# Dealing the scan's steps out over the first 66 units of a block in place of all 76 (hybrid encoder trunk, 8 cores)

## The chip, the cores and the metric

One Trainium2 chip, all 8 cores. Each core computes one of the 8 sequences of the batch, all with the same program and no exchange between them. The metric is the device time in microseconds of the slowest core, as a median over runs; a change counts as faster or slower beyond 2%.

## The reference, cut to what matters

Two layers over x of shape (8, 2048, 1024). Each layer is a mixer, an output projection, a residual and a SwiGLU feed-forward part. Layer 0's mixer is an S5 scan beside an SSD scan, layer 1's is retention beside gated linear attention (GLA).

```python
for layer in range(DEPTH):
    hn = rmsnorm(h, norm_mix_g[layer])
    proj = hn @ in_w                       # combined input projection
    ...                                    # layer 0: S5 and SSD, layer 1: retention and GLA
    mix = jnp.concatenate([y_a, y_b], axis=-1) @ out_w
    h = h + mix
    hn = rmsnorm(h, norm_ffn_g[layer])
    h = h + (jax.nn.silu(hn @ w_gate) * (hn @ w_up)) @ w_down
return rmsnorm(h, final_norm_g)
```

SSD, retention and GLA are chunked: a chunk gives its output from its own scores and from a state carried over from the chunk before.

## The kernel before

A core holds the transposed activations hT (1024 features on 128 partitions by 8 tiles, 2048 tokens) in SBUF and works on four blocks of 512 tokens. Each layer ends in a stage in which two streams are woven into one program on all five engines (`weave`): stream 0 is the mixer's scan (`ssd_stream` in layer 0, `attention_stream` in layer 1), stream 1 the dense work (`f_stream`). The change touches only the order in which these two are woven.

**Stream 1** has units. A block is a row of 16 output-product units ("out", L1351), 4 "gap" units (in which the last 4 down products of the block before are done, if that block is in the set `deferred`), 44 gate/up units ("gu", 8 matmuls of 128x512, L1374) and 12 or 16 down units ("dn", 11 matmuls, L1329). That is 76 units, or 80 for a block outside `deferred`; layer 0 defers blocks 0 to 2, layer 1 blocks 0 and 1. VectorE turns every second gu unit into an activation tile (L1430, here called a gate), after ScalarE's SiLU (L1407), and adds the out and dn products to hT (L1422, L1435). The products go through three PSUM banks, so a gu unit waits for the gate two units back. GpSimd loads every unit's weights 7 units ahead into a ring of 8 slots (L1301), float32 in DRAM and bf16 in SBUF. Only the first 32 gu units of layer 1 come from a bf16 copy (`b_gu`).

**Stream 0** has steps: 10 per chunk of 128 tokens in layer 0, 5 per chunk and head family in layer 1, so 40 steps per block in both. A step k of an iteration i holds one small piece on each engine. In layer 0: PE's decay products (L1577, L1579; k 0, 1, 3, 5) with ScalarE's exponentials (L1637; k 1, 2, 4, 6), score products (L1586, k 6), outputs (L1614, L1617; k 2, 4), VectorE's x_Y (L1678 to L1701), x_RH (L1662), x_sc (L1721, k 9) and x_yb (L1688, k 4), which is the mixer's output for the projection. In layer 1: scores (L2440, k 0), mask (L2516, k 1), outputs (L2454, L2456, k 1), state products (L2463, k 2), gating a_fin (L2550, k 2), state update (L2526) and transposes (L2476, k 3), statistics (L2534 to L2542) and the output a_yc (L2557), both k 4. The scores of an iteration wait for the a_yc of the step right before them, as both use one PSUM bank. SyncE loads a chunk's Q, K, Ks and V (L2408 to L2411) as soon as the state products of two chunks back are done, and the Gs behind them (L2418).

A block's first out unit waits for the last output of that block's chunks (`mix_ready`). `plan_of` writes out the order: one entry 1 per unit, and behind it as many 0 as there are steps to be done by then. `first` is the number of steps that must stand ahead of a block; the last of them is the very step that holds the x_yb or a_yc for which the block's first out unit waits. 4 steps lie in the first 20 units, the others are spread over the units that follow:

```python
want = first + (head * s // 20 if s < 20 else head + (s - 19) * (span - head) // (per - 20))
plan += [0] * (want - done)
```

Every engine runs its own instructions in this order, and waits only on semaphores.

Of the kernel before, what the change touches and what calls it, by code (L numbers as in the profile page):

```python
# [1195 lines left out]
def evenly(n_a, n_b):  # L1196

    return [w for _, w in sorted([((i + 0.5) / n_a, 0) for i in range(n_a)] + [((i + 0.5) / n_b, 1) for i in range(n_b)])]


def plan_of(n_mix, mix_of_block, deferred, lead=0):

    plan, done = [], 0
    for b in range(NB):
        per = len(f_order(deferred)[0][b])
        first = mix_of_block[b]
        if b == 0 and lead:
            plan += evenly(first, lead)
            done = first
        plan += [0] * (first - done)  # L1210
        done = first
        last = mix_of_block[b + 1] if b + 1 < NB else n_mix
        span = last - first
        head = min(4, span)
        for s in range(per):
            plan.append(1)
            want = first + (head * s // 20 if s < 20 else head + (s - 19) * (span - head) // (per - 20))
            plan += [0] * (want - done)
            done = want
    plan += [0] * (n_mix - done)  # L1220
    return plan
# [20 lines left out]
def f_order(deferred):  # L1242

    steps, start, adds, n, a = [], {}, {}, 0, 0
    for b in range(NB):
        late = [(b - 1, i) for i in range(12, 16)] if b - 1 in deferred else []
        row = [("out", b, i) for i in range(16)] + [("gap", b, j) for j in range(4)] + [("gu", b, m) for m in range(2 * FT)]
        row += [("dn", b, i) for i in range(12 if b in deferred else 16)]
        steps.append(row)
        for kind, _, i in row:  # L1250
            if kind == "gap":
                if late:
                    start["dn", late[i][0], late[i][1]] = n
                    n += 1
            else:
                start[kind, b, i] = n
                n += 1
        for dt_ in range(8):
            adds["out", b, dt_] = a + dt_
        a += 8  # L1260
        for dt_ in [6, 7] if late else []:
            adds["dn", b - 1, dt_] = a
            a += 1
        for dt_ in range(6 if b in deferred else 8):
            adds["dn", b, dt_] = a
            a += 1
    return steps, start, adds
# [487 lines left out]
def mixer0_ffn0(C):  # L1755
# [19 lines left out]
    def mix_load(b, u):  # L1775
# [5 lines left out]
        if u == 20 and b + 1 < NB:  # L1781
# [4 lines left out]
    ffn_ = f_stream(C, 0, 12, "p_out0", mix_k, mix_ready, mix_load, f_buffers(C), C.psums("f_ps", 3, [128, 512], F32),  # L1786
                    lambda: None, lambda b: nc.vector.wait_ge(*h_in[b].at(0)), {0, 1, 2})
    plan = plan_of((NT + 2) * 10, [(4 * b + 5) * 10 + 5 for b in range(NB)], {0, 1, 2})
    last = sum(len(row) for row in f_order({0, 1, 2})[0][:NB - 1])
    after = [last + 25 + n * 38 // 26 for n in range(26)] + [last + 68]  # L1790
# [880 lines left out]
def mixer1_ffn1(C, vg, mem):  # L2671
# [28 lines left out]
    def dense(eng):  # L2700
# [5 lines left out]
        return run  # L2706

    plan = plan_of((2 * NT + 3) * 5, [(8 * b + 10) * 5 for b in range(NB)], {0, 1}, 64)
    last = 64 + sum(len(row) for row in f_order({0, 1})[0][:NB - 1])
    after = [last + i * 16 // 24 for i in range(24)] + [last + 18] + [last + 22 + i * 3 // 2 for i in range(24)]  # L2710
# [71 lines left out]
```

## Time and profile before

| | |
|---|---|
| time, median of 3 runs | 2302.69 us (2299.67 to 2611.31) |
| the profiled execution's own time | 2302.59 us |
| its span on core 0, the slowest | 2301.1 us |
| spans of all cores | 2276.1 to 2301.1 us |
| PE / DVE / ACT / POOL busy | 87% / 50% / 36% / 31% |
| layer 0's woven stage (core 0) | from 513 us to about 1151 us |
| layer 1's woven stage (core 0) | from 1604 us to the end |

The span is the time from the first to the last instruction of the slowest core; 1.5 us of the profiled execution's time lie outside it. That execution is within 0.1 us of the median, so that differences of its span can be put against the median. The chain that ended last is TensorE's for 72% of the span: what counts is a wait of TensorE.

### The profile page before, as it was taken

The numbers are of one execution on the slowest core, as the hardware profiler recorded it, in microseconds if no ns is written. First come the engines' busy times: TensorE is split into PE (matmuls) and PEld (weight loads), VectorE is DVE, ScalarE is ACT, GpSimd is POOL, SyncE is SP. The second block draws the span as 40 slices with busy tenths as digits, with TensorE's granted clock in tenths as the row PEclk, the third lists the DMA queues.
The fourth block names the chain that finished last, engine by engine and source line by source line (L and its number), as shares of the span: only waits on it lengthen the run. The fifth ranks groups of instructions, "written<-read, shape, count | busy, mean of one in ns | idle before, by whom it ended". The sixth has DMA issues, their size and how long they took to land.

```text
span 2301.1 us, 35493 instructions; the slowest of 8 cores (2276.1 to 2301.1 us)
## 1 busy us (share of the span) xinstructions
PE 1994.9 (87%) x11428; PEld 936.1 (41%) x11428; DVE 1155.1 (50%) x1685; ACT 822.5 (36%) x1247; POOL 717.6 (31%) x1029
## 2 busy tenths in 40 slices
PE   4777778449999999999969999798998996999997
PEld 1533443113444444444424444344454453454343
DVE  8667787665537545521184233244454453353342
ACT  4145556324614615313121344343331331231411
POOL 7011001354534534422104200122353452453231
PEclk9789899559999999999989999899999998999999
DMA  7334334448899999889763642555679678779596
GB/s 182 52 63 79 72 82 117 120 102 148 146 172 160 146 175 151 139 135 145 124 126 96 138 110 72 139 142 144 155 171 172 168 177 151 160 170 145 118 226 142
DMA packets 232146, 312.51 MB, mean 136 GB/s; under 512 B 80080, under 2 KB 143632, under 8 KB 230048
## 3 DMA queue, kind: packets, MB, share of 16 engines
q0 software_dynamic: 89328, 196.71, 50.7%
q1 hardware_dynamic: 142640, 113.53, 16.8%
q8 instruction: 99, 1.62, 0.3%
q14 instruction: 79, 0.65, 0.1%
HBM read 421.24 MB, written 60.42 MB: 209 GB/s over the span
## 4 chain that ended last, share of the span: by engine, by line
PE 72%; DVE 11%; DMA 5%; issue 5%; ACT 4%; SPq 1%; POOL 1%; POOLq 0%; DVEq 0%; ACTq 0%; PEldq 0%
PE f_ps L1374 13%; PE l_ps L1374 12%; PE l_ps L1926 8%; PE f_ps L1329 7%; PE l_ps L1329 7%; PE l_ps L1351 5%; PE f_ps L1351 4%; PE l_x L2064 2%; PE px L856 2%; DVE rs L928 1%; PE l_x L2103 1%; PE l_x L2109 1%; DMA a_V<-d_V 1%; DVE hT L398 1%; PE px L866 1%
## 5 line engine op out<-in xcount | busy, mean ns | idle before, releaser
L1374 PE MATMUL f_ps<-f_hn,f_w 128*128 128x512 bf16 x1408 | 325.4, 383 | 7.9 <-DVE f_aT L1430 4.4
L1374 PE MATMUL l_ps<-l_region 128*128 128x512 bf16 x1408 | 324.3, 384 | 9.0 <-DVE l_region L1453 7.5
L1926 PE MATMUL l_ps<-l_region 128*128 128x512 bf16 x1024 | 243.2, 390 | 16.7 <-ACT l_region L1937 7.9
L1374 PEld LDWEIGHTS f_ps<-f_hn,f_w 128*128 128x128 bf16 x1408 | 135.1, 98 | 176.8 <-issue 23.7
L1374 PEld LDWEIGHTS l_ps<-l_region 128*128 128x128 bf16 x1408 | 136.9, 98 | 169.6 <-issue 22.9
L1301 POOL DMA_DIRECT2D f_w<-p_gu x176 | 95.0, 542 | 200.8 <-PE f_ps L1374 157.2
L1329 PE MATMUL l_ps<-l_region 128*128 128x512 bf16 x704 | 156.8, 379 | 0.8 <-DMA l_region<-p_dn 0.8
L1329 PE MATMUL f_ps<-f_aT,f_w 128*128 128x512 bf16 x704 | 155.6, 379 | 0.0
L1926 PEld LDWEIGHTS l_ps<-l_region 128*128 128x128 bf16 x1024 | 99.9, 100 | 133.2 <-issue 32.5
L1937 ACT ACTIVATE l_region<-l_ps 128x512 bf16<-128x512 f32 x128 | 75.8, 597 | 194.0 <-PE l_ps L1926 167.5
L1430 DVE TENSOR_TENSOR f_aT<-f_sg,f_ps 128x512 bf16<-128x512 f32 x88 | 60.3, 687 | 164.0 <-PE f_ps L1374 145.0
L1351 PE MATMUL l_ps<-a_yc,l_region 128*128 128x512 bf16 x512 | 122.7, 392 | 21.2 <-DVE a_yc L2557 13.5
L1407 ACT ACTIVATE l_region<-l_ps 128x512 f32<-128x512 f32 x88 | 52.6, 598 | 229.6 <-PE l_ps L1374 229.6
L928 DVE SCALAR_TENSOR_TENSOR rs<-xr,cw,rs 128x512 f32<-128x512 f32 x144 | 107.0, 751 | 41.1 <-POOL xr L946 16.8
L1430 DVE TENSOR_TENSOR l_region<-l_region,l_ps 128x512 bf16<-128x512 f32 x88 | 60.4, 687 | 132.6 <-PE l_ps L1374 132.6
L1301 POOL DMA_DIRECT2D l_region<-b_gu x128 | 69.8, 546 | 163.6 <-PE l_ps L1374 109.2
L856 PE MATMUL px<-hT 128*128 128x512 bf16 x384 | 97.3, 400 | 25.4 <-ACT xr L901 13.5
L1329 PEld LDWEIGHTS f_ps<-f_aT,f_w 128*128 128x128 bf16 x704 | 68.0, 98 | 82.0 <-issue 1.4
L1329 PEld LDWEIGHTS l_ps<-l_region 128*128 128x128 bf16 x704 | 68.4, 98 | 79.7 <-issue 1.6
L1407 ACT ACTIVATE f_sg<-f_ps 128x512 f32<-128x512 f32 x88 | 52.6, 598 | 114.6 <-PE f_ps L1374 114.2
L1351 PEld LDWEIGHTS l_ps<-a_yc,l_region 128*128 128x128 bf16 x512 | 51.1, 100 | 86.0 <-issue 30.8
L1422 DVE TENSOR_TENSOR hT<-l_ps,hT 128x512 f32<-128x512 f32 x32 | 22.2, 692 | 112.1 <-PE l_ps L1351 112.1
(379 smaller groups left out, 3394.3 us busy)
## 6 DMA issues: line engine op xcount, KB each, us to landing
f_w<-p_gu POOLq DMA_DIRECT2D x176, 256.0 KB, 5.9
l_region<-b_gu POOLq DMA_DIRECT2D x128, 256.0 KB, 3.7
f_w<-p_dn POOLq DMA_DIRECT2D x64, 352.0 KB, 9.9
l_region<-p_dn POOLq DMA_DIRECT2D x64, 352.0 KB, 9.8
l_region<-p_out POOLq DMA_DIRECT2D x64, 256.0 KB, 5.6
f_w<-p_out POOLq DMA_DIRECT2D x64, 192.0 KB, 5.4
l_region<-p_gu POOLq DMA_DIRECT2D x48, 256.0 KB, 8.1
l_region<-p_vg POOLq DMA_DIRECT2D x9, 1024.0 KB, 9.7
```

Of the source, the lines that this page charges most:

```text
L398: ins = v.scalar_tensor_tensor(hnT[:, k, b * 512:(b + 1) * 512], x_half(b, k // 4)[:, k % 4, :], C.gcols[:, 0, k:k + 1], rs[:], ALU.mult, ...
L856: ins = t_.matmul(px_now, ring[slot][:, k, c0:c0 + 128], hnT[:, k, b * 512:(b + 1) * 512], start=(k == 0), stop=(k == KT - 1))
L928: v.scalar_tensor_tensor(acc[it % 3][:], xr[it % 3][:, k:k + 512], cw[:, ft, k:k + 1], acc[it % 3][:], ALU.mult, ALU.add).then_inc(*tapped ...
L1301: g.dma_start(out=ring[n % R][:, 0:k, :].rearrange("p k f -> p (k f)"), in_=src[i]).then_inc(*w_in[n % R].inc())
L1329: ins = t_.matmul(bank, w[:, k, :], aT[:, f, :], start=(f == 0), stop=(f == FT - 1))
L1351: ins = t_.matmul(ps[1 + dt_ % 2][:], w[:, k, :], mix_k(b, kk), start=(kk == 0), stop=(kk == nk - 1))
L1374: ins = t_.matmul(ps[i % 3][:], w[:, k, :], hn[:, k, :], start=(k == 0), stop=(k == KT - 1))
L1407: s.activation(sg[n % 2][:], ps[(i - 1) % 3][:], AF.Silu).then_inc(*silued.inc())
L1430: v.tensor_tensor(aT[:, ft, :], sg[n % 2][:], ps[(2 * ft + 1) % 3][:], ALU.mult).then_inc(*acted.inc())
L1926: ins = nc.tensor.matmul(C.P3[n % 3][:], hnT[:, k, t * 128:(t + 1) * 128], w_ring[i % 3][:, k, :], start=(k == 0), stop=(k == KT - 1))
L1937: nc.scalar.activation(vst[n % 4], C.P3[n % 3][:], AF.Silu if isg else AF.Copy).then_inc(*made.inc())
L2064: ins = t_.matmul(r_banks(n)[half], wqk[isk][:, k, c0:c0 + 128], hnT[:, k, blk], start=(k == 0), stop=(k == KT - 1))
```

## The change

In each block the steps behind the first four are spread over `per - 30` units where it was `per - 20`, and cut off at `span`. With 76 units, steps come at 36 in 46 units (0.78 per unit) where they came at 36 in 56 (0.64), and the last stands behind unit 65 (the second dn unit), where it stood behind unit 75, the last one. The first 20 units of a block keep their order. For a block of 80 units it is 36 in 50 where it was 36 in 60. The last block of each layer has one step left here, and nothing of weight moves.

```diff
@@ plan_of
             plan.append(1)
-            want = first + (head * s // 20 if s < 20 else head + (s - 19) * (span - head) // (per - 20))
+            want = first + (head * s // 20 if s < 20 else min(span, head + (s - 19) * (span - head) // (per - 30)))
             plan += [0] * (want - done)
             done = want
```

No instruction is added or taken away; SyncE's own order is the same, and the other four engines' orders change. TensorE at the end of block 0 of layer 0, before (x_r_1 and x_r_2 are PSUM banks of the scan, f_ps those of the dense stream):

```order
L1577 MATMUL x_r<-x_RH,x_LT 128x512
L1579 MATMUL x_r<-x_negm,identb 128x512
L1329 MATMUL f_ps<-f_aT,f_w 128x512 x11
L1614 MATMUL x_r<-x_xdt,x_sc 128x64 x8
L1617 MATMUL x_r_1<-x_state_bf,x_CT 128x256 x2
L1351 MATMUL f_ps<-x_ya,f_w 128x512 x4
L1351 MATMUL f_ps<-x_yb,f_w 128x512 x8
```

and in the changed kernel:

```order
L1577 MATMUL x_r<-x_RH,x_LT 128x512
L1579 MATMUL x_r<-x_negm,identb 128x512
L1329 MATMUL f_ps<-f_aT,f_w 128x512 x11
L1614 MATMUL x_r<-x_xdt,x_sc 128x64 x8
L1617 MATMUL x_r_1<-x_state_bf,x_CT 128x256 x2
L1329 MATMUL f_ps<-f_aT,f_w 128x512 x110
L1351 MATMUL f_ps<-x_ya,f_w 128x512 x4
L1351 MATMUL f_ps<-x_yb,f_w 128x512 x8
```

Ten down units (110 matmuls) now stand between the scan's last step and the next block's output products. VectorE at the end of block 0 of layer 1, before (the statistics and the output a_yc of one step, between the adds to hT):

```order
L2526 SCALAR_TENSOR_TENSOR a_st<-a_st,l_x 128x256 x4
L1435 TENSOR_TENSOR hT<-l_ps,hT 128x512
L2534 TENSOR_REDUCE a_stat<-rs 128x4
L2536 TENSOR_REDUCE a_stat<-a_oS 128x4
L2537 TENSOR_SCALAR a_stat<-a_stat 128x4
L2538 TENSOR_TENSOR a_stat<-a_stat 128x4
L2539 SCALAR_TENSOR_TENSOR a_stat<-a_stat 128x4
L2557 TENSOR_TENSOR a_yc<-l_x,ngT 128x8x128
L1422 TENSOR_TENSOR hT<-l_ps,hT 128x512 x5
```

and in the changed kernel:

```order
L2526 SCALAR_TENSOR_TENSOR a_st<-a_st,l_x 128x256 x4
L2534 TENSOR_REDUCE a_stat<-rs 128x4
L2536 TENSOR_REDUCE a_stat<-a_oS 128x4
L2537 TENSOR_SCALAR a_stat<-a_stat 128x4
L2538 TENSOR_TENSOR a_stat<-a_stat 128x4
L2539 SCALAR_TENSOR_TENSOR a_stat<-a_stat 128x4
L2557 TENSOR_TENSOR a_yc<-l_x,ngT 128x8x128
L1435 TENSOR_TENSOR hT<-l_ps,hT 128x512 x6
L1422 TENSOR_TENSOR hT<-l_ps,hT 128x512 x5
```

All six adds of down products now stand behind the last a_yc; before, the last of them stood ahead of its statistics. TensorE in the middle of block 0 of layer 1, around the scores of the fourth iteration that starts in it, before:

```order
L2463 MATMUL l_x<-a_V,a_Ks 128x256 x4
L1374 MATMUL l_ps<-l_region 128x512 x16
L2476 MATMUL l_x<-identb,a_fin 128x128 x8
L1374 MATMUL l_ps<-l_region 128x512 x24
L2440 MATMUL l_x<-a_Q,a_K 128x128 x4
L1374 MATMUL l_ps<-l_region 128x512 x8
```

and in the changed kernel:

```order
L2463 MATMUL l_x<-a_V,a_Ks 128x256 x4
L1374 MATMUL l_ps<-l_region 128x512 x16
L2476 MATMUL l_x<-identb,a_fin 128x128 x8
L1374 MATMUL l_ps<-l_region 128x512 x16
L2440 MATMUL l_x<-a_Q,a_K 128x128 x4
L1374 MATMUL l_ps<-l_region 128x512 x8
```

Between the transposes and the next scores there were always three gate/up units; now there are two at four of the seven places of a block, and three at the others.

## Rows read from the trace of the kernel before

**Rows 1.** Cores: span and mean granted TensorE clock.

```profile
core 0: 2301.1 us, clock 0.932
...
core 4: 2299.4 us, clock 0.934
```

**Rows 2.** Waits of PE, core 0, 500 to 1125 us: total us, times, longest.

```profile
PE x_r L1614 <- DVE x_yb L1688: 9.3, 9, 2.2
...
PE x_r L1586 <- ACT x_seg L1637: 3.0, 5, 0.9
...
PE f_ps L1351 <- DVE x_yb L1688: 2.2, 1, 2.2
```

**Rows 3.** Waits of PE, core 0, 1590 to 2301 us.

```profile
PE l_ps L1351 <- DVE a_yc L2557: 13.5, 3, 5.8
PE l_x L2440 <- DMA a_V<-d_V: 11.6, 1, 11.6
...
PE l_x L2440 <- DVE a_yc L2557: 2.1, 2, 1.9
```

**Rows 4.** The same waits on core 2.

```profile
PE l_x L2440 <- DVE a_yc L2557: 4.1, 3, 1.9
```

**Rows 5.** Timeline, PE, layer 0's first boundary: start, us, instruction, count [idle before].

```profile
673.74 0.39 PE L1614 MATMUL x_r<-x_xdt,x_sc 128*128 128x64 bf16 x8 [2.19 <-DVE x_yb L1688]
...
674.38 1.89 PE L1351 MATMUL f_ps<-x_ya,f_w 128*128 128x512 bf16 x4
```

**Rows 6.** Timeline, DVE and PE, the boundary of layer 1's blocks 0 and 1.

```profile
1769.44 1.21 DVE L2534 TENSOR_REDUCE a_stat<-rs 128x4 f32<-128x1024 f32 x1
...
1772.74 1.22 DVE L2557 TENSOR_TENSOR a_yc<-l_x,ngT 128x1024 bf16<-128x1024 bf16 x1
1774.21 8.39 PE L1351 MATMUL l_ps<-a_yc,l_region 128*128 128x512 bf16 x32 [5.49 <-DVE a_yc L2557]
1782.66 3.62 PE L1351 MATMUL l_ps<-a_yc,l_region 128*128 128x512 bf16 x16
```

**Rows 7.** Timeline, SP and PE, block 1 of layer 1: a chunk's load and its use.

```profile
1876.06 0.37 SPq L2408 DMA_DIRECT2D a_Q<-d_QsT  x1
...
1888.54 0.64 SPq L2411 DMA_DIRECT2D a_V<-d_V  x1
1910.67 0.58 PE L2440 MATMUL l_x<-a_Q,a_K 128*128 128x128 bf16 x4 [11.56 <-DMA a_V<-d_V]
1911.05 4.81 PE L1374 MATMUL l_ps<-l_region 128*128 128x512 bf16 x16
```

**Rows 8.** DMA issues, 1840 to 1875 us, then 1875 to 1900 us: us to landing.

```profile
a_V<-d_V SPq DMA_DIRECT2D x1, 512.0 KB, 6.9
...
a_V<-d_V SPq DMA_DIRECT2D x1, 512.0 KB, 21.9
```

**Rows 9.** Timeline, PE, block 0 of layer 1.

```profile
1732.65 0.38 PE L2440 MATMUL l_x<-a_Q,a_K 128*128 128x128 bf16 x4 [1.93 <-DVE a_yc L2557]
```

**Rows 10.** Timeline, POOL, DVE and PE, layer 0: x_sc beside GpSimd's work.

```profile
713.60 1.92 POOL L1746 TENSOR_TENSOR x_xdd<-x_x,x_wdd 128x1024 bf16<-128x1024 bf16 x1
713.95 5.58 DVE L1721 TENSOR_TENSOR x_sc<-x_seg,x_CBm 128x2048 bf16<-128x2048 f32 x1 [0.17 <-DVE x_CBm L1713]
720.28 1.89 PE L1374 MATMUL f_ps<-f_hn,f_w 128*128 128x512 bf16 x8 [2.21 <-DVE f_aT L1430]
...
746.91 2.29 DVE L1721 TENSOR_TENSOR x_sc<-x_seg,x_CBm 128x2048 bf16<-128x2048 f32 x1
```

**Rows 11.** Stretches: us, busy us of PE, PEld, DVE, ACT, POOL, PEclk, DMA share, GB/s.

```profile
640.00:780.00 140.00, 133.76 (x682) 59.81 (x681) 77.21 (x84) 54.33 (x70) 58.44 (x84) 0.99 0.96 162
...
1816.00:1866.00 50.00, 50.00 (x283) 25.59 (x282) 31.75 (x52) 19.44 (x30) 25.08 (x35) 1.00 0.57 177
```

**Rows 12.** DMA, 672 to 840 us: a queue's share of the engines; issues to landing.

```profile
q0 software_dynamic: 11205, 20.80, 82.2%
...
f_w<-p_dn POOLq DMA_DIRECT2D x16, 352.0 KB, 10.3
```

## The prediction

> **What bounds the kernel now.** I read the cores first [rows 1], then the waits of TensorE by stage [rows 2, 3], then the timeline at each long wait. TensorE's chain decides the end, and in the woven stages it is almost never idle: in 140 us of layer 0 it is busy for 133.76 us at a granted clock of 0.99 [rows 11]. So only its waits can be won, and the reader is to look for those that the order of steps makes.
>
> There are two kinds at a block's end. In layer 0 the last step's output products wait 2.19 us for x_yb [rows 5]: VectorE reaches it only behind the add of the last down unit, which itself waits for TensorE. The longest x_yb wait is 2.2 us in both rows [rows 2], and it comes at each of three boundaries. In layer 1 the out units wait 13.5 us for a_yc in three times, 5.8 at most [rows 3]. The timeline shows why: behind the last down unit VectorE starts its statistics at 1769.44 and a_yc at 1772.74, and the out units start at 1774.21, 5.49 us late [rows 6]. All that work stands behind the last unit's add and could have been done before.
>
> A third wait of the slowest core lies inside a block: 11.6 us for V, once [rows 3]. The load of that chunk began at 1876.06, V was only issued at 1888.54, behind the others in SyncE's queue, and scores could start at 1910.67 [rows 7]. V then took 21.9 us to land, against 6.9 us for the chunk before [rows 8]. The difference is what it meets: up to 1866 us the weights are the bf16 copy, and the DMA engines are busy for 0.57 [rows 11]; behind it come float32 gate/up and down weights. On core 2 the scores wait for a_yc alone [rows 4], and the table's shortest span, 2276.1, is its own: 25 us less than core 0's.
>
> **The boundaries, removed.** After the change ten down units, 110 matmuls, lie between a block's last step and the next out unit. At 0.216 us each (a run of 16 ends 3.62 us after its start, with 0.38 for a single one: 3.24 over 15 [rows 6, 9]) that is 24 us, against 5.5 us of late work on VectorE. These waits go whole: 3 x 2.2 = 6.6 us in layer 0 and 13.5 us in layer 1. I name what is late next: the weights of the first out unit, which are loaded 7 units ahead (below).
>
> Behind such a wait TensorE is granted less clock. The 32 matmuls behind 1774.21 take 8.39 us where 0.38 + 31 x 0.216 = 7.1 were due, 1.3 more; in layer 0, 4 take 1.89 for 1.03 [rows 5, 6]. The slow ones there match the lower of the two levels (1.2 GHz, where the others run at 2.4). I count the 1.3 us at two boundaries per layer, as the third of layer 1 waits only 13.5 - 5.5 - 5.8 = 2.2 us and none may follow: 4 x 1.3 = 5.2 us. The bounds are 0 and 6 x 1.3 = 7.8.
>
> **The load of V, which moves too.** SyncE issues a chunk's loads when TensorE has done the state products of the step at offset 22 of the block's 40, and the scores at offset 30 need them. Worked out with the plan's formula, these stood behind units 49 and 61 and now stand behind 44 and 54. So the load has 10 units of time where it had 12: it had 1899.1 - 1876.1 = 23.0 us (the scores' start less their wait [rows 7]), two units of 8 x 0.216 = 1.7 us more than now, so about 20 are left. But it comes five units earlier. GpSimd loads 7 units ahead, and float32 weights begin with unit 52, so they begin to be issued at unit 45: before, the load came four units behind that point; now it comes one unit ahead of it, into DMA engines busy for 0.57 [rows 11]. The nearest rows on both sides are the chunk before (V 6.9 us, no long block on SyncE) and this one (34.6 us from the first issue to the scores) [rows 7, 8]. I take the light side, since most of the loads are issued before a float32 load can crowd them, and put the wait at nothing: 11.6 + 1.2 of lower clock behind it (16 matmuls in 4.81 for 3.62 [rows 6, 7]) = 12.8 us. The bounds are 0 and 12.8. On core 4 and any other with such a wait the same goes.
>
> **Denser steps, added cost.** No instruction is added, so a cost can only be a wait. In layer 1 the scores wait for the a_yc of the step before. One such wait is 1.93 us [rows 9]; cores without the V wait have 4.1 us of them in all, core 0 2.1 [rows 3, 4]. Now at four of seven places of a block only two units, not three, lie between transposes and scores, 1.73 us less to hide VectorE's statistics. Following VectorE from its gate through statistics (3.3) to a_yc (1.2) [rows 6], I find about 1.5 us at the place where the step falls on an even unit, 0.5 at another, 0.7 behind the norm at a block's start: 2.8, call it 3 per block. Three blocks give 9, less the 2.1 there already: +7. The bounds: 0, and one full 1.93 at each of the 4 shorter places of 3 blocks, 23 us less 2.1 = 21.
>
> In layer 0 the same count has TensorE wait for x_seg (3.0 us in all now [rows 2]) and x_yb inside blocks (9.3 less the boundaries' share). Some x_yb waits go, since fewer outputs fall right behind a gate; an exponential between two SiLUs with a table load on either side comes later. I take +1 us per block, +3; bounds -2 and +7. ScalarE's and GpSimd's moved work is hidden behind TensorE units as now; the gates keep two units of slack.
>
> VectorE's x_sc shows the sharpest price. It takes 2.29 us alone and 5.58 when it starts 0.35 us behind GpSimd's x_xdd, and then TensorE stands 2.21 us for a gate [rows 10]. The Trainium skill (SBUF — State Buffer, the section with the two separate sides) says that the port pair shared by VectorE and GpSimd is an exclusive lock held for a whole instruction. The rows agree in kind. By that rule denser steps meet more often, which is a rival below.
>
> **The sum.** Span 2301.1 - 6.6 - 13.5 - 5.2 - 12.8 + 7 + 3 = 2273.0; with the 1.5 us outside it 2274.5. The profiled execution is within 0.1 us of the median, so the forecast is **2274 us**, 1.2% faster. Cores without the V wait gain 12.8 less, but core 2 is 25 us ahead, so core 0 or 4 [rows 1] stays last.
>
> **Rivals.**
>
> *The V wait stays* on one of the slow cores, as float32 weights catch the load after all: 20 us are less than the 34.6 it took [rows 7]. The sum is 2274 + 11 to 13 = 2286. For it: the shorter time. Against: the earlier start. The Trainium skill (DMA: Bandwidth & Descriptors, "Queues, rings and completion order") says that each DMA engine goes round its queue rows packet by packet; by that rule many small packets of Q and K get little per turn as soon as weights are queued, as at 1876, and the time would be this rival's. Chance 0.2.
>
> *Weights come late.* With the scan's steps gone, ten down and 16 out units run at TensorE's full rate. In a block of layer 0 the weights take 82.2% of the DMA engines' time, and all transfers 0.96 [rows 11, 12]. A down unit needs 11 x 0.216 = 2.38 us, its load lands in 10.3 [rows 12] of the 7 x 2.38 = 16.7 that it has, so 6 us are spare. If the other transfers pile up there and take 10 us, 4 us are missing at each of five boundaries: 2274 + 20 = 2294. For it: the share. Against: no wait for a down unit's weights in layer 0 in the rows of waits that I read. Chance 0.1.
>
> *VectorE falls behind inside blocks*, by the lock above: 3.3 us at each x_sc that meets GpSimd, 2.2 us for TensorE, at the 9 places of layer 0 that the change moves: 2274 + 9 x 2.2 = 2294. Chance 0.1.
>
> *Slower than before*: scores of layer 1 wait at every place, all 8 per block and 24 in three blocks, 1.93 us each and each with 1.3 us of low clock behind it: 24 x 3.2 = 77 us in place of the +7, so 2274 + 70 = 2344. It makes the kernel slower from (2302.6 - 2267.5) / 3.2 = 11 places on, 2267.5 being the sum without the +7. Against: I find real slack at most places. Chance 0.06.
>
> *The change doesn't do what it says*: the last step could still come late if VectorE is behind by more than 24 us; nothing shows that, 0.01. The forecast's own case has the remaining 0.53.
>
> **How the numbers follow.** The forecast's case spans 2274.5 less its costs and the rest of their bounds (10 + 2 + 2.6 of clock: 2260) to 2284, with half of the costs' upper bounds (14 for 10) and no clock regained (5.2). The three rivals that end at 2286 to 2294 hold 0.4. A range of 2259 to 2298 leaves out the slower side and little else. A measurement of this kernel can tell about 2%, that is 46 us: faster by more would need 2256.6, less than all gains with no cost (2264.5), so 0.05; slower needs 2348.7, the far end of one rival, so 0.03; within 2% 0.92.
>
> **What would show it.** In the changed profile the a_yc and x_yb waits at L1351 and the 2.2 us before the last L1614 are gone; TensorE runs 110 matmuls of L1329 and then L1351 without idle time. The V row is gone from the waits of L2440 on all cores, and the a_yc row of L2440 grows from 2.1 to about 9 us. Waits of L1329 or L1351 for weights would show the second rival, gates in L1374's waits the third. The forecast is wrong if the load of V lands later than 20 us on any core that is late already.

## The result, and the profile after

The changed kernel takes 2280.28 us (median of 5 runs) against 2302.72 (5 runs) of the kernel before. The ratio is 0.9897, 95% interval 0.9873 to 0.992: about 1% faster, which counts as no change at the bound of 2%. The forecast was 2274 us. Each of the two sets holds one run near 2600 us, on a chip whose cores were then clocked lower; the ratio leaves these out. The profiled execution after took 2287.4 us, so it is 7 us above the median of its kernel, where the one before was at it.

"Answers [rows n]" marks the same view, taken from the trace of the changed kernel. Cores, after (answers [rows 1]):

```profile
core 0: 2285.9 us, clock 0.931
core 1: 2273.2 us, clock 0.934
...
core 6: 2269.2 us, clock 0.930
core 7: 2280.3 us, clock 0.926
```

Waits of TensorE on core 0 in layer 0, after, 500 to 1115 us (answers [rows 2]; total us, times, longest):

```profile
PE x_r L1614 <- DVE x_yb L1688: 6.2, 4, 2.1
PE x_r L1586 <- ACT x_seg L1637: 4.1, 5, 1.7
PE f_ps L1351 <- DVE hT L1435: 2.8, 3, 0.9
PE f_ps L1374 <- DVE f_aT L1430: 2.7, 2, 1.3
```

And in layer 1, after, 1590 to 2301 us (answers [rows 3]):

```profile
PE l_x L2440 <- DVE a_yc L2557: 9.0, 8, 1.9
PE l_ps L1351 <- DVE hT L1435: 1.9, 2, 0.9
```

Three things are to be seen. The out units (L1351) no longer wait for x_yb or a_yc, which was 2.2 and 13.5 us. They wait for something that no row of before shows: hT, five times, 4.7 us in all. And the row for V is gone, on this core and on the seven others, while the scores (L2440) wait 9.0 us for a_yc where it was 2.1. (Another wait for V, of 10 to 14 us near 1450 us, lies ahead of layer 1's stage on every core in both kernels, and is not meant here.) The new wait in the timeline, at the first boundary of layer 0 (answers [rows 5]), VectorE and then TensorE:

```profile
678.07 0.69 DVE L1435 TENSOR_TENSOR hT<-f_ps,hT 128x512 f32<-128x512 f32 x1 [4.06 <-PE f_ps L1329]
...
678.90 1.02 PE L1351 MATMUL f_ps<-x_ya,f_w 128*128 128x512 bf16 x4 [0.95 <-DVE hT L1435]
```

and between blocks 0 and 1 of layer 1 (answers [rows 6]):

```profile
1772.88 0.69 DVE L1435 TENSOR_TENSOR hT<-l_ps,hT 128x512 f32<-128x512 f32 x1 [4.06 <-PE l_ps L1329]
1773.72 7.07 PE L1351 MATMUL l_ps<-a_yc,l_region 128*128 128x512 bf16 x31 [0.95 <-DVE hT L1435]
```

The first out unit writes into the PSUM bank of the down product that was finished last, so it waits for the add of that product (0.69 us and the way to it). Before, this add stood ahead of the scan's last output and was long done by the time that TensorE went on. Behind the short wait the clock stays at its upper level: 4 matmuls take 1.02 us, not 1.89 [rows 5]. In layer 1 the first four out units, 32 matmuls, take 7.07 us, where they took 8.39 [rows 6]; the row counts 31, as one record is missing, but 0.38 + 31 x 0.216 = 7.08 is the length of 32.

To compare layer by layer I take from each trace the start of the first L1351 and the start of the last L1329 of a layer; between them lies its woven stage. What lies ahead of layer 0's stage and between the two is not touched by the change.

| us | ahead of it | layer 0's stage | between | layer 1's stage |
|---|---|---|---|---|
| before, core 0 | 513.4 | 636.9 | 454.3 | 682.4 |
| after, core 0 | 517.4 | 632.5 | 458.0 | 663.9 |
| before, all cores | 500.1 to 513.4 | 632.2 to 636.9 | 450.8 to 459.6 | 668.3 to 687.6 |
| after, all cores | 504.1 to 517.7 | 629.1 to 635.2 | 449.6 to 458.4 | 661.8 to 664.4 |

Core 0 gained 4.4 us in layer 0 and 18.5 in layer 1, and lost 7.7 in the two parts whose order of instructions is the same. Those parts differ as much between cores of one run, so nothing ties this loss to the change; I take it as belonging to this one profiled execution. The four cores that waited for V before (0, 3, 4 and 7, 10.5 to 14.5 us) had stages of 682.4 to 687.6 us in layer 1, the other four 668.3 to 673.3. After, all eight lie within 2.6 us.

### The profile page after: what moved, and what is told of

Read it like the earlier page. It is cut to its first block, busy times and chain, and to the rows that moved or that the text cites. A ratio compares the mean times of both kernels' runs of the same rounds, so it can differ in the third digit from the quotient of the medians.

```text
span 2285.9 us, 35305 instructions; the slowest of 8 cores (2269.2 to 2285.9 us)
## 1 busy us (share of the span) xinstructions
PE 1984.9 (87%) x11236; PEld 935.9 (41%) x11428; DVE 1166.8 (51%) x1685; ACT 827.1 (36%) x1251; POOL 715.3 (31%) x1029
## 4 chain that ended last, share of the span: by engine, by line
PE 64%; DVE 7%; DMA 3%; issue 3%; ACT 2%; POOL 1%; SPq 0%; DVEq 0%; ACTq 0%; POOLq 0%; PEldq 0%
PE f_ps L1374 12%; PE l_ps L1374 11%; PE l_ps L1926 7%; PE f_ps L1329 7%; PE l_ps L1329 6%; PE l_ps L1351 5%; PE f_ps L1351 3%; PE l_x L2064 2%; PE l_x L2103 1%; PE l_x L2109 1%; DMA d_V<-l_region 1%; DVE x_sc L1721 1%; DVE a_stat L2534 1%; DVE a_yc L2557 1%; PE l_x L2090 1%
## 5 line engine op out<-in xcount | busy, mean ns | idle before, releaser
L1374 PE MATMUL l_ps<-l_region 128*128 128x512 bf16 x1371 | 320.8, 383 | 12.9 <-DVE l_region L1453 8.3
L1926 PE MATMUL l_ps<-l_region 128*128 128x512 bf16 x997 | 241.5, 392 | 18.3 <-ACT l_region L1937 9.8
L1329 PE MATMUL l_ps<-l_region 128*128 128x512 bf16 x689 | 153.9, 379 | 1.2 <-DMA l_region<-p_dn 0.4
L1329 PE MATMUL f_ps<-f_aT,f_w 128*128 128x512 bf16 x689 | 153.2, 379 | 1.0 <-issue 0.3
L1351 PE MATMUL l_ps<-a_yc,l_region 128*128 128x512 bf16 x500 | 118.6, 385 | 9.4 <-DMA l_region<-p_out 6.9
L856 PE MATMUL px<-hT 128*128 128x512 bf16 x378 | 102.2, 419 | 25.6 <-POOLq L162 12.4
L1329 PEld LDWEIGHTS f_ps<-f_aT,f_w 128*128 128x128 bf16 x704 | 68.4, 98 | 83.0 <-issue 1.9
L1329 PEld LDWEIGHTS l_ps<-l_region 128*128 128x128 bf16 x704 | 68.6, 98 | 82.2 <-issue 1.2
L1435 DVE TENSOR_TENSOR hT<-f_ps,hT 128x512 f32<-128x512 f32 x32 | 22.1, 691 | 116.9 <-PE f_ps L1329 116.9
L1415 ACT ACTIVATE f_sq<-hT 128x512 bf16<-128x512 f32 x32 | 20.2, 630 | 166.9 <-DVE hT L1422 166.8
## 6 DMA issues: line engine op xcount, KB each, us to landing
l_region<-p_dn POOLq DMA_DIRECT2D x64, 352.0 KB, 10.9
```

Of the source, the lines that this page charges most:

```text
L856: ins = t_.matmul(px_now, ring[slot][:, k, c0:c0 + 128], hnT[:, k, b * 512:(b + 1) * 512], start=(k == 0), stop=(k == KT - 1))
L1329: ins = t_.matmul(bank, w[:, k, :], aT[:, f, :], start=(f == 0), stop=(f == FT - 1))
L1351: ins = t_.matmul(ps[1 + dt_ % 2][:], w[:, k, :], mix_k(b, kk), start=(kk == 0), stop=(kk == nk - 1))
L1374: ins = t_.matmul(ps[i % 3][:], w[:, k, :], hn[:, k, :], start=(k == 0), stop=(k == KT - 1))
L1926: ins = nc.tensor.matmul(C.P3[n % 3][:], hnT[:, k, t * 128:(t + 1) * 128], w_ring[i % 3][:, k, :], start=(k == 0), stop=(k == KT - 1))
```

## The experiments

All of them are compared with the kernel before on the same chip. "Stage" is the woven stage as in the table above.

### One layer at a time

`e1_layer1` deals layer 1's steps out over `per - 30` units and leaves layer 0 as it was; `e2_layer0` does the reverse.

```diff
-def plan_of(n_mix, mix_of_block, deferred, lead=0):
+def plan_of(n_mix, mix_of_block, deferred, lead=0, ahead=10):
...
+            want = ... min(span, head + (s - 19) * (span - head) // (per - 20 - ahead))
```

> The change in layer 1 alone; layer 0 keeps its old order. Theory (the gain is the boundary waits of each layer, plus the wait for V in layer 1): the ratio is 0.992 (about 18 us of the 22), the a_yc waits at L1351 are replaced by waits for hT of 1.9 us in all, the wait of L2440 for V is gone on all eight cores, and the a_yc wait of L2440 is 10 to 11 us; layer 0's woven stage lasts as before (about 636 us). Rival (the layers are coupled, or most of the gain is layer 0's, or chance in the unwoven parts): 0.996 or more.

> The change in layer 0 alone; layer 1 keeps its old order. Theory: layer 0's woven stage is 4 to 5 us shorter (636 to 631), and the V wait stays on three or four cores with 10 to 15 us, since the slowest core is one of these: ratio 0.998. Rival (a shorter layer 0 also relieves layer 1): the V wait goes, ratio 0.993.

Measured: e1_layer1 0.9932 (0.9906 to 0.9958), its layer 1 stages 661.9 to 663.9 us, no wait for V on any core, layer 0 as before. e2_layer0 0.9984 (0.9959 to 1.0009), its layer 0 stages 630.2 to 632.8; layer 1 has 671.8 to 674.6 on seven cores and 683.5 on core 2, the only one that waits for V (11.4 us), which also is the slowest (2292.5). So most of the gain is layer 1's, and in these traces the slowest core is one that waits for V, where any does. e2_layer0 also shows how much the number of such cores changes with the execution: layer 1's order is that of the kernel before, which had four of them, and here there is one.

### The bank that the first out unit waits for

`e4_bank` is the changed kernel with the banks of the last down products of a deferred block exchanged, so that the first out unit gets the bank that came free one product earlier.

```diff
+        if b in deferred and dt_ >= 4:
+            return ps[(1, 0, 1, 2)[dt_ - 4]][:]
...
-    ... added("dn", b - 1, 5 if b - 1 in deferred else 5 + dt_)
+    ... added("dn", b - 1, 4 if b - 1 in deferred else 5 + dt_)
```

> The changed kernel, but in blocks whose last down products are deferred the last two kept down products swap PSUM banks, so that the next block's first out unit needs the bank of the last but one. Theory (the 0.95 us left at each boundary is the out unit's wait for that bank, which the old a_yc wait hid): the waits of L1351 for hT go from 4.7 us in all to about 0, the time falls by 4 to 5 us to a ratio of 0.988. Rival (they are replaced by a wait for something else there, weights above all): the waits change their name and the ratio stays 0.990.

Measured: 0.9874 (0.9844 to 0.9903), median 2274.47 us. No out unit of any core waits for hT; layer 0's stages are 626.5 to 628.0 us, 4.2 less in the mean than after (631.4), layer 1's 658.9 to 664.1. Without this wait the kernel stands at the forecast time. The intervals of the two ratios (0.9844 to 0.9903, and 0.9873 to 0.992 for the changed kernel) overlap, so it is the vanished rows and the shorter stages that show the 4.7 us, and not the medians alone.

### The load of V, by where it stands

`e3_late_load` is the changed kernel with layer 1's steps up to the scores of the third chunk at their old places (load behind unit 49, scores behind 61) and the last nine drawn together.

```diff
+            if lead:
+                x = (s - 19) * (span - head) // (per - 20) if s <= per - 15 else 27 + (s - (per - 15)) * 9 // 11
```

> As the changed kernel, but in layer 1 the steps up to offset 30 keep their old places and only the last nine are drawn together, so that they end three units ahead of the block's end: the third load of a block comes behind unit 49 again and is used behind unit 61. Theory (the wait for V goes because the load comes ahead of the float32 weights): waits of L2440 for V of 10 to 15 us are back on some cores, the boundary waits for a_yc stay away, L2440 waits for a_yc about 4 us; ratio about 0.994. Rival (the V wait goes because the boundaries no longer hold anything up, or was chance): no V wait on any core, and with fewer waits inside blocks it is faster than the changed kernel: 0.987.

`e5_ahead4` spreads both layers' steps over `per - 24` units, so that the load stands behind unit 47 and the scores behind 58:

> Both layers' steps spread over per - 24 units, so that they end 4 units ahead of the next output products. In layer 1 the steps at offsets 22 and 30 (third load of a block, and the scores that use it) stand behind units 47 and 58; float32 weights begin to be issued at unit 45. Theory (the boundaries' gain needs only some 6 us of cover, and the load of V is late only if it is issued behind the float32 weights): four down units are 9.5 us, so the waits for a_yc and x_yb at the out units are gone as with ten; the wait for V is there on some cores and none on others, with layer 1's stage at about 656 us without it and 667 us with it; the scores' waits for a_yc fall from 10 us to about 5. The median is 2280 to 2290 us. Rival (the V wait went with the room left by the end of the block, not with the load's place): no core waits for V, median 2272 us. Rival (the boundary needs more cover than 9.5 us): a wait of 1 to 3 us for a_yc stays at each of layer 1's boundaries.

Measured, e3_late_load: 0.9916 (0.9883 to 0.9948). V is late on cores 1, 2, 5 and 6 with stages of 666.4 to 668.2 us, and not on the others with 654.5 to 657.8. e5_ahead4: 0.991 (0.9893 to 0.9927), median 2290.87, stages of layer 1 662.0 to 664.1 with and 653.2 to 655.5 without the wait. No boundary waits for a_yc or x_yb in either. The row of e3 and the row of e5, core 1, layer 1:

```profile
PE l_x L2443 <- DMA a_V<-d_V: 11.2, 1, 11.2
```

```profile
PE l_x L2440 <- DMA a_V<-d_V: 9.2, 1, 9.2
```

With the load and its use 12 and 11 units apart V is late on half of the cores; with 10 apart but both earlier it is on none. So the place counts, not the room. The second thing that e5 shows I had not forecast: layer 0's stages took 635.8 to 642.7 us, no better than before (632.2 to 636.9). Four gates are waited for, 8.6 us in all, where the changed kernel has two (2.7 us). The first of them on core 0, and the longest kind of x_seg wait:

```profile
580.42 2.34 PE L1374 MATMUL f_ps<-f_hn,f_w 128*128 128x512 bf16 x8 [2.10 <-DVE f_aT L1430]
601.06 0.27 PE L1586 MATMUL x_r<-x_CT,x_BT 64*128 64x128 bf16 x2 [1.71 <-ACT x_seg L1637]
```

### What V meets on its way

The forecast named the float32 gate/up weights, issued from unit 45 on. Behind them, from unit 57, come the float32 down weights, 352 KB each in place of 256. In the trace of before, five of these are issued in the 10 us behind V's own issue at 1888.54 [rows 7]. Four kernels tell the two apart. `e9_f32_early` is the changed kernel with float32 gate/up loads already from unit 37:

```diff
-"gu": (C.w1_gu if layer and i < 32 else Wg, 8)
+"gu": (C.w1_gu if layer and i < 24 else Wg, 8)
```

> The changed kernel's order of steps, untouched; only the gate/up weights of units 44 to 51 of a block in layer 1 are loaded as float32 in place of the bf16 copy (i < 24 for i < 32), so that float32 loads begin to be issued at unit 37, seven units ahead of the chunk's load behind unit 44. Theory (the load of V is late because float32 weight loads are ahead of it on the DMA engines): waits of 5 to 13 us for V come back at L2440 on four or more of the eight cores, at the same place as in the kernel before, with layer 1's stage 8 to 13 us longer there; median 2286 to 2295 us. Rival (V is late when too few units lie between its load and its use, or when a step's end moves it): the load and its scores stand where they stand in the changed kernel, so no core waits for V and the median is 2280 us. Rival (float32 weights slow TensorE's own loads first): waits of the gate/up units for weights, over 3 us, with or without V.

`e10_gu_bf16` is the kernel before without float32 gate/up weights in layer 1:

```diff
+        i = i % 32 if layer and kind == "gu" else i
```

> The kernel before, with the weights of units 52 to 63 of layer 1 (gate/up 32 to 43) read from the first rows of the bf16 copy: those 12 units multiply by other weights (left out), with the same instructions. No float32 gate/up load is left in layer 1; the down weights stay float32, 352 KB in bf16 per unit, and begin to be issued at unit 57. New theory (V is late when it is in flight together with the down weights, not with the gate/up ones): the wait for V stays at L2440 on some cores, 3 or more of 8, 8 to 14 us each, and the median is within 1% of the kernel before. The prediction's theory (float32 gate/up loads from unit 45 crowd it out): no wait for V on any core, median about 2290 us.

`e11_dn_bf16` is the kernel before with light down weights in layer 1:

```diff
-"dn": (Wd, 11)
+"dn": (C.w1_gu, 8) if layer else (Wd, 11)
...
-    ins = t_.matmul(bank, w[:, k, :], aT[:, f, :], ...)
+    ins = t_.matmul(bank, w[:, k % 8 if layer else k, :], aT[:, f, :], ...)
```

> The kernel before, with layer 1's down weights read from the bf16 copy, 8 tiles in place of 11, of which three are used twice: the down products of layer 1 are not the reference's (left out), with the same instructions on TensorE. The float32 gate/up loads of units 52 to 63 stay. New theory (the down weights are what V meets): no wait for V on any core, L1 stages of all cores within 3 us of each other, about 671 us, median 2287 to 2293 us. The prediction's theory (float32 gate/up): the wait for V stays on 3 or more cores, 8 to 14 us.

`e12_dn_early` is the changed kernel with the heavy loads from unit 49 on:

```diff
+        if layer and kind == "gu" and i >= 36:
+            src, k, i = Wd, 11, i - 36
```

> The changed kernel, with gate/up units 36 to 43 of layer 1 loading a down unit's weights (352 KB in bf16, from float32) in place of their own: those units multiply by other weights (left out). Loads of the heavy kind so begin at unit 49 and not 57, five units behind the chunk's load (behind unit 44) and five ahead of its scores (54), much as in the kernel before (eight behind, four ahead). New theory: the wait for V comes back on 3 or more cores, 5 to 14 us, and the median rises to 2287 to 2296 us. The prediction's theory (the load only has to be issued ahead of float32 gate/up loads, which begin at unit 45 as they do in the changed kernel): no wait for V, median within 4 us of 2280.

Measured:

| kernel | ratio (95%) | wait for V, us | layer 1's stages, us |
|---|---|---|---|
| e9_f32_early | 0.993 (0.9885 to 0.9975) | under 0.7 on two cores | 665.1 to 669.6 |
| e10_gu_bf16 | 0.9925 (0.9902 to 0.9948) | none on all 8 | 668.3 to 672.2 |
| e11_dn_bf16 | 0.9968 (0.9936 to 1.0) | 4.4 and 4.3 on two cores | 668.3 to 679.5 |
| e12_dn_early | 0.9917 (0.9885 to 0.9949) | none on all 8 | 667.0 to 673.0 |

Two theories fell here. e9 and e12 refute the simple forms of both: a float32 load ahead of V, or a heavy one behind it, does not make V late. e10 shows that without float32 gate/up loads V is in time at the old place, e11 that light down loads cut the wait from 10.5 to 14.5 us down to 4.4 at most. The wait has two parts, and SyncE's queue shows the first. The load in block 1, core 0 of e10, starting with Q:

```profile
1862.43 0.37 SPq L2409 DMA_DIRECT2D a_Q<-d_QsT  x1
...
1863.47 4.16 SPq L2411 DMA_DIRECT2D a_Ks<-d_Kst  x1
1867.67 0.74 SPq L2412 DMA_DIRECT2D a_V<-d_V  x1
```

The load that was late in e11, core 3, in block 0:

```profile
1703.01 0.37 SPq L2408 DMA_DIRECT2D a_Q<-d_QsT  x1
...
1704.75 13.44 SPq L2410 DMA_DIRECT2D a_Ks<-d_Kst  x1
1718.23 1.99 SPq L2411 DMA_DIRECT2D a_V<-d_V  x1
```

and in the changed kernel, core 0 (answers [rows 7]):

```profile
1868.97 0.37 SPq L2408 DMA_DIRECT2D a_Q<-d_QsT  x1
...
1870.02 2.64 SPq L2410 DMA_DIRECT2D a_Ks<-d_Kst  x1
1872.70 1.47 SPq L2411 DMA_DIRECT2D a_V<-d_V  x1
...
1888.40 0.39 PE L2440 MATMUL l_x<-a_Q,a_K 128*128 128x128 bf16 x4
```

The first part is the issue of Ks. SyncE stays in it for 3.5 to 15.1 us at this place of the kernel before, and for 2.1 to 4.3 without float32 gate/up loads (e10); all that stands behind it, here V, is issued late. The second is V's own way, and it lands in 21.9 us among the down weights [rows 8] and in 9.7 in the changed kernel:

```profile
a_V<-d_V SPq DMA_DIRECT2D x1, 512.0 KB, 9.7
```

Each kernel has 16 such loads (the third of a block, blocks 0 and 1, 8 cores), in us:

| load | issue of Ks | V issued behind Q | V lands in | wait for V |
|---|---|---|---|---|
| before, 4 that are late | 11.0 to 15.1 | 12.5 to 16.8 | 18.3 to 22.6 | 10.5 to 14.5 |
| before, the other 12 | 3.5 to 10.5 | 4.7 to 11.8 | 8.7 to 12.5 | none |
| e10_gu_bf16, all 16 | 2.1 to 4.3 | 3.2 to 5.4 | 5.5 to 8.0 | none |
| e11_dn_bf16, V issued 12.5 us or more behind Q (5) | 10.8 to 13.4 | 12.5 to 15.2 | 9.9 to 14.0 | 4.4 at most |
| e12_dn_early, all 16 | 1.7 to 4.1 | 2.7 to 5.2 | 8.0 to 14.5 | none |
| changed kernel, all 16 | 1.4 to 3.0 | 2.5 to 4.1 | 8.0 to 13.7 | none |

So the parts don't just add up: the first brings on the second. In the kernel before, a V that is issued 12.5 us or more behind Q comes among the down weights and needs over 18 us; one that is issued up to 11.8 us behind it needs 12.5 at most. With light down weights (e11) the same delay of the issue is followed by 14 us at most, and without float32 gate/up loads (e10) the delay isn't there. In e5, where the load stands two units nearer to the down weights, a delay of 11.0 to 12.1 us was enough: the four late V's needed 15.6 to 18.8 us. In e9 the issue of Ks took 6.73 us on core 0 and V landed in 8.5, just in time, as two waits under 0.7 us show. Why the issue of Ks took only 3.5 to 10.5 us at 12 of the 16 places of before stays open.

The changed kernel's third load escapes both, as it stands ahead of the float32 loads. The next load of the block, the fourth, now meets both. On core 0, block 1:

```profile
1895.37 0.37 SPq L2408 DMA_DIRECT2D a_Q<-d_QsT  x1
...
1896.49 15.89 SPq L2410 DMA_DIRECT2D a_Ks<-d_Kst  x1
1912.42 0.71 SPq L2411 DMA_DIRECT2D a_V<-d_V  x1
...
1948.07 0.39 PE L2440 MATMUL l_x<-a_Q,a_K 128*128 128x128 bf16 x4
```

```profile
a_V<-d_V SPq DMA_DIRECT2D x1, 512.0 KB, 26.0
```

It takes 43.0 us from Q's issue to V's landing, more than the 34.4 of the late load of before. At 15 of the 16 places the issue of Ks takes 11.0 to 19.0 us and V 22.7 to 27.2. But the scores that need it stand in the next block's out units, 52.7 us behind Q's issue, so nothing waits. The change did not make the crowd go away; it put into it a load with room for it.

### Denser and less dense

`e6_ahead20` is the changed kernel with `per - 40` in both layers, one step per unit.

> Both layers' steps spread over per - 40 units: one step per unit, ending 20 units ahead. Every place between transposes and the next scores in layer 1 now holds two units (some 21 in three blocks, where the changed kernel has 12). Theory (each two-unit place costs a wait for a_yc, 0.8 us in the mean as in the changed kernel: 9.9 us for 12): 17 us of a_yc waits at the scores, layer 1's stage 670 us; no V wait; no wait at any boundary but the 0.95 us for the bank; layer 0 costs 3 to 10 us more for x_seg and x_yb. Median about 2290 to 2297 us. Rival (the prediction's slower case: every such wait drags a stretch of low clock behind it, 3.2 us a place): layer 1's stage over 700 us, median over 2330. Rival (density is free, only the place of the end counts): the same as the changed kernel, 2280.

Measured: 0.9941 (0.9921 to 0.996). Layer 1's stages are 663.3 to 667.6 us, less than expected: the scores wait 9.6 us for a_yc in 11 times on core 0, where the changed kernel has 9.0 in 8 (both from 1590 us on). The stage stays within 6 us of the changed kernel's, which leaves no room for low clock behind each such wait. Layer 0 lost more than expected, 642.8 to 647.5 us, 13 more than after; its list of waits, core 0, begins

```profile
PE x_r L1586 <- ACT x_seg L1637: 13.6, 8, 1.7
PE x_r L1614 <- DVE x_yb L1688: 8.3, 6, 2.1
```

Layer 0 does not go by density alone: 4, 10 and 20 units ahead, its stages are 638.7, 631.4 and 644.8 us in the mean, with 635.3 before, so the least dense of the three is not the best. A part of the spread is the clock. All cores of a kernel have nearly the same waits in layer 0, but behind the waits between blocks and inside them the lower clock followed once to three times per core before, and from never (cores 2, 4, 5 and 6) to four times (core 3) in the changed kernel, at some 1.7 us each (the first 45 us of the stage not counted).

`e7_groups` and `e8_groups_shift` are e4_bank with layer 1's steps in groups of five units with a sixth left free, so that three units always lie between transposes and scores (four at a block's first place in the second kernel, which stands one unit later).

```diff
+            if lead and s >= 20:
+                x = 0 if s == 20 else 1 + 5 * max(0, (s - 23) // 6) + (min(5, (s - 23) % 6 + 1) if s >= 23 else 0)
```

> As e4_bank, but layer 1's steps from offset 4 on stand in groups of five behind five units in a row and none behind the sixth, the first group behind units 23 to 27: always three units between the transposes and the next scores, the load's step behind unit 43, its scores behind 53, the end behind unit 63. Theory (the 9.9 us of a_yc waits at the scores come from the two-unit places alone, not from density): these waits fall to 0 to 3 us, no V wait, layer 1's stage falls from 661 to about 652 us, the median to 2265 us. Rival (steps in five units in a row make other waits, for the mask, the state or the gating, or gates that come late): the a_yc waits go, but 5 to 15 us of new waits at the outputs, state products or gate/up units come, stage 660 to 668, median 2275 or more.

> As e7_groups with all of layer 1's groups one unit later (units 24 to 28, and so on), so that each step falls on a unit of the other parity, against VectorE's gates at every second unit. Theory: within 5 us of e7_groups in layer 1's stage, as with three units there is room for a gate on either side (650 to 657 us). Rival (the parity sets the wait: the statistics stand behind a gate at one of the two): one of the two has waits for a_yc of 1 to 2 us at each of about 21 places, so 20 to 40 us apart.

Measured: e7_groups 0.9819 (0.98 to 0.9838), median 2270.26; e8_groups_shift 0.981 (0.9791 to 0.9829), median 2268.04, the fastest of all and about 1.9% faster than the kernel before; both intervals reach across the bound of 2%, so neither can be called faster by it, or the same. Layer 1's stages are 651.2 to 655.5 and 648.6 to 655.0 us, no core waits for V, and the a_yc row has shrunk to one wait on core 0 of e8, which lies ahead of the stage:

```profile
PE l_x L2481 <- DVE a_fin L2555: 1.2, 3, 0.6
PE l_x L2445 <- DVE a_yc L2562: 0.8, 1, 0.8
```

The same 36 steps end here behind unit 63 (e7) and 64 (e8), where the changed kernel ends them behind unit 65. The a_yc waits came from the places with two units, not from density, and the unit's parity makes no difference that can be measured.

## Why the forecast came out 6 us low

It put core 0's span at 2273.0 us, and the profiled execution has 2285.9. By its own steps, on core 0:

| step | forecast, us | measured, us |
|---|---|---|
| boundary waits, layer 0 | -6.6 | -6.6 + 2.8 for hT |
| boundary waits, layer 1 | -13.5 | -13.5 + 1.9 for hT |
| lower clock behind them | -5.2 | -3.5 and -3.2 |
| V, with the clock behind it | -12.8 | -12.8 |
| a_yc waits inside blocks | +7 | +6.9 |
| layer 0 inside blocks | +3 | +1.2 of waits, +1.7 of clock |
| other waits of layer 1 | 0 | +1.9 |
| parts not touched | 0 | +7.7 |

**"These waits go whole" is the step that failed.** The x_yb and a_yc waits did go, but the out units now wait for the add of the last down product, 0.95 us five times. I looked for what is late next among the weights and not among the banks. The rows of before held what was needed: the out unit and the last down product share a bank, and with a scan step no longer between them, only the add is left. e4_bank removed the wait and gave the time back. "TensorE runs 110 matmuls of L1329 and then L1351 without idle time", which was to show the forecast right, missed for the same reason.

**The V wait** went at its full size, as taken, and the room was 19.4 us (1869.0 to 1888.4), as worked out. e3 and e5 bring it back by its place alone. The reason given, a load issued ahead of most of the float32 gate/up loads, holds for the first part, the issue; e10 confirms it. That V then travelled among the down weights was only named in passing, and had no term; by e11 it makes over half of the wait. The rival "the V wait stays" had the right danger: e9, with seven units of float32 loads ahead of V, is just in time.

**The clock.** The forecast counted 1.3 us at four boundaries, two per layer. Four it is on core 0, but they lost more; in layer 0 they are the first and the third, while the second, with as long a wait as the first, lost nothing. Before, core 0, behind the second and the third boundary:

```profile
838.47 0.39 PE L1614 MATMUL x_r<-x_xdt,x_sc 128*128 128x64 bf16 x8 [2.19 <-DVE x_yb L1688]
...
839.11 1.04 PE L1351 MATMUL f_ps<-x_ya,f_w 128*128 128x512 bf16 x4
...
997.59 1.02 PE L1351 MATMUL f_ps<-x_ya,f_w 128*128 128x512 bf16 x4 [2.18 <-DVE x_yb L1688]
998.45 3.38 PE L1351 MATMUL f_ps<-x_yb,f_w 128*128 128x512 bf16 x8
```

The first boundary lost 0.9 us in the 4 matmuls of [rows 5] and 0.9 in the 8 that follow (2.77 us for 1.89), the third 1.5 in the 8 above and 0.2 in the 4 behind them, the second nothing: 3.5 us. In layer 1 it is 1.3 (8.39 for 7.07) and, at the second boundary, 1.9:

```profile
1953.93 8.98 PE L1351 MATMUL l_ps<-a_yc,l_region 128*128 128x512 bf16 x32 [5.84 <-DVE a_yc L2557]
```

The third boundary there lost nothing, as assumed. Against that, the changed kernel has one more low stretch inside layer 0's blocks (behind an x_seg wait of 1.70 at 792.68), 1.7 us. That the term came out near its forecast on core 0 is in part luck, as the number of these stretches differs between cores with the same waits.

**In-block cost.** In layer 1 the a_yc row grew from 2.1 to 9.0 us, 6.9 for the 7 forecast. The places named are there too: 1.48, 0.65 and 0.51 us in block 1, for the 1.5, 0.5 and 0.7 forecast. In layer 0 x_yb, x_seg and gate waits inside blocks, between 540 and 1000 us, were 10.3 us before and are 10.9 after: the kinds moved as named (one x_seg wait of 1.70 in each of two blocks, one x_yb wait of 1.87 in each of two), but two gate waits fell from 2.21 to 1.33. Two waits for SiLU add 0.6, and the clock 1.7. The forecast had no term for the last block of layer 1, where gate/up weights now come 1.6 us late in three times.

**The rivals.** *Weights come late*: at the boundaries it fell. In layer 0's row for the first out unit there is 0.3 us more, L1329 waits 0.4 us in layer 1 (0.8 before), and the down loads land in 11.2 us (10.3 [rows 12]). *VectorE falls behind* is true in a small way. x_sc met GpSimd more often, 6 of 11 times where it was 3 of 11, at 5.37 to 5.58 us, and no gate was waited for at the new ones. The price came by another path. ScalarE's exponential waits for x_sc to end, its SiLUs then come late, and with them the gate ahead of x_yb. Two blocks of the changed kernel, core 0, at the same place of the order, with a meeting and without:

```profile
582.38 5.46 DVE L1721 TENSOR_TENSOR x_sc<-x_seg,x_CBm 128x2048 bf16<-128x2048 f32 x1
...
587.92 1.28 ACT L1637 ACT_TABLE_LOAD   x1 [4.53 <-DVE x_sc L1721]
...
597.78 0.39 PE L1614 MATMUL x_r<-x_xdt,x_sc 128*128 128x64 bf16 x8 [1.87 <-DVE x_yb L1688]
...
745.39 2.28 DVE L1721 TENSOR_TENSOR x_sc<-x_seg,x_CBm 128x2048 bf16<-128x2048 f32 x1
...
758.81 0.39 PE L1614 MATMUL x_r<-x_xdt,x_sc 128*128 128x64 bf16 x8 [0.38 <-DVE x_yb L1688]
```

A third block, with a meeting at 907.5, has 1.87 again, and all eight cores show the two values. So a meeting costs TensorE 1.5 us there, at two places; no run changes the meeting alone. In e5 a gate follows right behind, and TensorE waits 2.1 us each time. The lengthened x_sc agrees with the lock that the Trainium skill (SBUF — State Buffer, the section with the two separate sides) describes, and its 3.3 us are not those of one GpSimd operation. Behind x_xdd (713.60 to 715.52 [rows 10]) stands a second one:

```profile
715.47 1.91 POOL L1748 TENSOR_TENSOR x_Tt<-x_x,x_Dt 128x1024 f32<-128x1024 bf16 x1
```

It ends at 717.38, and x_sc 2.15 us later, about the 2.29 us that it takes alone. *Slower*: needed 11 places with 3.2 us; e6 has 11 with 0.87 each, and no clock lost behind them on core 0 (on all cores, behind 4 of 87).

The sum of measured terms for the two stages is -23.2 us, against -22.9 in the stages. The other 7.7 us belong to that one execution: the median, 2280.28, lies 22.4 us below before's. Against the median the forecast is 6 us low, of which the bank is 4.7.

## What to carry to other kernels

When a wait is removed, ask for every resource of the instruction behind it what it would have waited for in that time, PSUM banks and their adds too, and not only for its inputs; here 4.7 of some 20 us came back that way. A step that is moved takes its loads along: compare where each load is issued and where it travels against the heavy loads in its neighbourhood, as an early place can win more than a longer lead. And look which load takes the old one's place in the crowd, and whether it has the room (here 43.0 us of 52.7). And if a chain of dependent steps must be packed, keep the one gap that is waited in and draw the others together, which took layer 1's stages from 661.8 to 651.4 us in the mean here.

## What was not expected of the hardware

The issue of one 256 KB load (Ks) held SyncE for 2.64 us (L2410 in the changed kernel, third load) and for 13.44 beside float32 loads (e11) or 15.89 (fourth load of the changed kernel). Where it took over 7 us (kernel before and changed kernel, all cores), it ended between 5.9 us ahead of the landing of Q and 1.3 behind it, and always at least 3.5 us ahead of that of K. So it goes with the progress of the loads ahead in the queue, without waiting for all of them; what it waits for is not shown.

Waits of 0.95 us at a boundary, and the 64 of 0.4 to 1.9 us at the scores on the changed kernel's eight cores, left TensorE's clock at the upper level (4 matmuls in 1.02 us at the boundary). Waits of 2.2 us, and of 1.7 and 1.87 in layer 0, were followed by the lower level at some places and not at others of the same kernel and core (2.19 us: 1.89 for 4 matmuls at 674.38, 1.04 at 839.11), and not at the same ones on all cores. Behind the waits of 5.49 and 5.84 us it followed on core 0 both times.
